# HGRN gates and samples in one stage, new sample states made in the later pass over v, eight conditioning units made in the HGRN prompt

## The diff under test

- `hgrn_samples` is gone. The output of a sample is made in `hgrn_gates` from the old state: q·f reads the old state (64 matmuls of 8 columns of queries against 128 columns of state), and the key's part is the number q·k of a sample and head times the row v, added by 8 matmuls into the same bank.
- The gates go in two halves of four heads, and the lower bound's Exp comes ahead of the Sigmoids.
- Only conditioning units 12 to 15 are made in this stage. Units 16 to 23 are made in `hgrn_prompt`, one in each of its 8 units, out of a one-slot ring; the ring of score banks goes from 4 to 3, the freed bank holds the conditioning unit.
- The new states are made in `peer_outputs` of layer 1, as those of the even mixer are in layer 0: 16 halves (a sample, 4 heads), each with a load of the old state, a broadcast load of the row v from DRAM, 8 VectorE operations and a store.

```diff
 def load_state(s, q, sp, layer, j):                       # peer_outputs, SyncE
+    if layer:
+        b, g = j // 2, j % 2
+        sp.dma_start(place[:, 0:512]..., s.io["state_hgrn_S"][0, b, 4 * g:4 * g + 4]...)
+        sp.dma_start(place[:, 512:1024], s.vrow_dram[b:b + 1, 512 * g:512 * g + 512].to_broadcast([P, 512]))
+        return
 def update_state(s, q, dve, layer, j):                    # peer_outputs, VectorE
-    if j < B:
+    if layer or j < B:
+        for h in range(4):
+            ins = v.tensor_scalar(values[:, h], values[:, h], key(h), None, ALU.mult)
+        link(ins)
+        for h in range(4):
+            ins = v.scalar_tensor_tensor(S[:, h], S[:, h], decayed(h), values[:, h], ALU.mult, ALU.add)
 def peer_outputs(s, q, layer):
-    states = STATES if layer == 0 else 0                  # now STATES (16) in both layers
...
 def hgrn_gates(s, o):
         def _(sp):
+            sp.dma_start(s.vrow_dram, o.v[0:B, TT, :]).then_inc(s.stored.sem, 16)
+            for b in range(B):
+                sp.dma_start(o.S8[:, b], s.io["state_hgrn_S"][0, b]...).then_inc(s.state_loaded[b].sem, 16)
-            for i in range(2, 10):                        # with two state loads behind each of the last four
+            for i in range(2, o.mods.count):              # count is 4
                 o.mods.load(sp, i)
         def _(pe):
-            o.mods.on_pe(pe, range(8))
+            o.mods.on_pe(pe, range(2))
+            pe.wait_ge(s.step_dve.sem, s.step_dve.at(4))
+            for h in range(CH):
+                ins = mm(ps[0:B, 5, h:h + 1], o.kq[:, h, :], s.ones[:, 0:1], start=True, stop=True)
+            for b in range(B):
+                pe.wait_ge(s.state_loaded[b].sem, s.state_loaded[b].at(16))
+                for h in range(CH):
+                    mm(out(h), o.qm[:, h, b, :], o.S8[:, b, h, :], start=b == 0 and h < 4, stop=False)
+            pe.wait_ge(s.step_dve.sem, s.step_dve.at(5))
+            for h in range(CH):
+                ins = mm(out(h), o.dk[:, h, :], o.v[:, TT, h * P:(h + 1) * P], start=False, stop=h >= 4)
+            o.mods.on_pe(pe, range(2, o.mods.count))
+            pe.wait_ge(s.step_act.sem, s.step_act.at(6))
+            for i in range(2):
+                ins = nc.tensor.transpose(ps[:, 7, i * P:(i + 1) * P], o.so[:, i, :], s.ident[:])
         def _(act):                                       # Exp, Sigmoid x2, units 0 and 1, Ln x2, then:
+            act.wait_ge(s.step_pe.sem, s.step_pe.at(2))
+            for g in range(4):
+                ins = nc.scalar.copy(o.so[some], ps[some, 6, 0:2 * P]...)
+            o.mods.on_act(act, range(2, o.mods.count))
         def _(dve):
+            for i, half in enumerate(halves):             # gates as before, on four heads at a time
+                dve.wait_ge(s.step_act.sem, s.step_act.at(2 + i))
...
+            v.tensor_copy(o.ks[:], o.k[:, :, T:N])
+            v.tensor_tensor(o.qm...[:, :, 0:B * B:B + 1], o.q[:, :, T:N], o.fs[:], ALU.mult)
+            v.tensor_tensor(o.kq[:], o.q[:, :, T:N], o.k[:, :, T:N], ALU.mult).then_inc(s.step_dve.sem, 1)
+            for i, half in enumerate(halves):             # scans, and o.dk between them
...
-def hgrn_samples(s, o):
...
 def hgrn_prompt(s, o):
-    SUBS, EXPS, SCORES, RING4 = NL + 1, NL + 2, NL - 1, 4
+    SUBS, EXPS, SCORES, RING4 = NL + 1, NL + 2, NL - 1, 3
         def _(act):                                       # in unit u, behind the copy of kT
+                o.mods.keep(act, u)
                 if u + 1 < len(units):
                     decays(u + 1)
+                o.mods.finish(act, u)
         def _(pe):                                        # in unit u, between the turned keys and the scores
+                if u:
+                    pe.wait_ge(s.mod_done.sem, s.mod_done.at(u))
+                o.mods.make(pe, u)
...                                                        # behind the scores
+                o.mods.turn(pe, u)
         def _(sp):
+            for i in range(o.mods.count):
+                o.mods.load(sp, i)
 def odd_layer(s, o):
-    o.mods = Mods(s, 1, 12, 24, s.raw[:, 0:2], None, bank_pairs(0, 1, 2, 3, 7) + [(1, 7)] + 4 * [(6, 7)])
+    o.mods = Mods(s, 1, 12, 16, s.raw[:, 0:2], None, bank_pairs(0, 1, 2, 3, 4))
...
+    o.mods = Mods(s, 1, 16, 24, wmod, rows, 8 * [(3, 3)])
     hgrn_prompt(s, o)
```

More of the change, by code:

```diff
@@ L3198, in state_place, with state_loads, state_stores, load_state @@
     return flat[:, 1024 * (j % 4):1024 * (j % 4) + 1024]
[L3201 to L3209, removed]
+def state_loads(layer, j):
+    return sum(32 if layer or i < B else 64 for i in range(j % 4, j + 1, 4))
+def state_stores(layer, j):
+    return sum(16 if layer or i < B else 32 for i in range(j % 4, j + 1, 4))
+def load_state(s, q, sp, layer, j):
     place, there = state_place(s, j), q.st_loaded[j % 4].sem
     if j >= 4:
-        sp.wait_ge(q.st_stored[j % 4].sem, q.st_stored[j % 4].at(state_stores(j - 4)))
+        sp.wait_ge(q.st_stored[j % 4].sem, q.st_stored[j % 4].at(state_stores(layer, j - 4)))
+    if layer:
+        b, g = j // 2, j % 2
+        sp.dma_start(place[:, 0:512].rearrange("p (h v) -> p h v", h=4),
+                     s.io["state_hgrn_S"][0, b, 4 * g:4 * g + 4].rearrange("h k v -> k h v")).then_inc(there, 16)
+        sp.dma_start(place[:, 512:1024], s.vrow_dram[b:b + 1, 512 * g:512 * g + 512].to_broadcast([P, 512])).then_inc(there, 16)
+        return
     if j < B:
@@ L3224, in load_state, with update_state @@
                      s.rrow_dram[b:b + 1, :, side, :].to_broadcast([64, 12, 64])).then_inc(there, 16)
-def update_state(s, q, dve, j):
+def update_state(s, q, dve, layer, j):
     v, place = s.nc.vector, state_place(s, j)
@@ L3230, in update_state @@
     kept, kept2 = (s.cols[:, 2, 64 * i:64 * i + 64].rearrange("p (i x) -> p i x", i=2) for i in range(2))
-    dve.wait_ge(q.st_loaded[j % 4].sem, q.st_loaded[j % 4].at(state_loads(j)))
-    if j < B:
+    dve.wait_ge(q.st_loaded[j % 4].sem, q.st_loaded[j % 4].at(state_loads(layer, j)))
+    if layer or j < B:
         S, values = (place[:, 512 * i:512 * i + 512].rearrange("p (h v) -> p h v", h=AH) for i in range(2))
-        at = lambda h: slice(h * B + j, h * B + j + 1)
-        for h in range(AH):
-            ins = v.tensor_scalar(values[:, h], values[:, h], kept[:, 1, at(h)], None, ALU.mult)
+        if layer:
+            first = 32 * (j % 2) + j // 2
+            key = lambda h: s.cols[:, 2, 64 + first + h * B:65 + first + h * B]
+            decayed = lambda h: s.cols[:, 2, first + h * B:first + h * B + 1]
+        else:
+            key = lambda h: kept[:, 1, h * B + j:h * B + j + 1]
+            decayed = lambda h: kept[:, 0, h * B + j:h * B + j + 1]
+        for h in range(4):
+            ins = v.tensor_scalar(values[:, h], values[:, h], key(h), None, ALU.mult)
         link(ins)
-        for h in range(AH):
-            ins = v.scalar_tensor_tensor(S[:, h], S[:, h], kept[:, 0, at(h)], values[:, h], ALU.mult, ALU.add)
+        for h in range(4):
+            ins = v.scalar_tensor_tensor(S[:, h], S[:, h], decayed(h), values[:, h], ALU.mult, ALU.add)
         ins.then_inc(q.st_done.sem, 1)
@@ L3250, in update_state, with store_state @@
     ins.then_inc(q.st_done.sem, 1)
-def store_state(s, q, sp, j):
+def store_state(s, q, sp, layer, j):
     place, away = state_place(s, j), q.st_stored[j % 4].sem
     sp.wait_ge(q.st_done.sem, q.st_done.at(j + 1))
+    if layer:
+        b, g = j // 2, j % 2
+        sp.dma_start(s.out[15][0, b, 4 * g:4 * g + 4].rearrange("h k v -> k h v"),
+                     place[:, 0:512].rearrange("p (h v) -> p h v", h=4)).then_inc(away, 16)
+        return
     if j < B:
@@ L3289, in _ @@
                     load_hidden(s, q, sp, n)
-                for j in range(states):
+                for j in range(STATES):
                     if n == STATE_FIRST + STATE_STEP * j:
-                        load_state(s, q, sp, j)
+                        load_state(s, q, sp, layer, j)
                     if n == STATE_FIRST + STATE_STEP * j + 6:
-                        store_state(s, q, sp, j)
-            for j in range(max(0, states - 4), states):
-                sp.wait_ge(q.st_stored[j % 4].sem, q.st_stored[j % 4].at(state_stores(j)))
+                        store_state(s, q, sp, layer, j)
+            for j in range(STATES - 4, STATES):
+                sp.wait_ge(q.st_stored[j % 4].sem, q.st_stored[j % 4].at(state_stores(layer, j)))
         @block.scalar
@@ L3302, in _ @@
                 high_w(s, q, act, n)
-            for j in range(max(0, states - 4), states):
-                act.wait_ge(q.st_stored[j % 4].sem, q.st_stored[j % 4].at(state_stores(j)))
+            for j in range(STATES - 4, STATES):
+                act.wait_ge(q.st_stored[j % 4].sem, q.st_stored[j % 4].at(state_stores(layer, j)))
             if layer < LAYERS - 1:
@@ L3322, in _ @@
                 gate_rows(s, q, dve, n)
-                for j in range(states):
```

(108 more changed lines are left out.)

## The program it belongs to

```python
mod = (sc @ ada_w[l] + ada_b[l])[:, None, :]          # 1024 x 6144 weights a layer
sh1, sc1, g1, sh2, sc2, g2 = jnp.split(mod, 6, axis=-1)
...
q = silu(q);  f = lb + (1 - lb) * sigmoid(f);  k = 1 - f
# a sample (T = 1), for every head:
S_new = f[:, None] * S + k[:, None] * v[None, :]      # hgrn_S of the samples
o     = q @ S_new
# the prompt: the same recurrence over 512 tokens, from a state of zero, in chunks
...
# PEER: hidden = gelu(u_tab @ x) * gate for all experts, out = hidden @ v_tab   (here as dense passes over u and v)
```

## Baseline

| what | before |
|---|---|
| median of the runs | 4439.86 us |
| the profiled execution: its time, its span in the trace | 4445.99 us, 4444.3 us |
| TensorE busy in the span | 4198.5 us (94%) |
| VectorE busy | 2883.9 us (65%) |
| ScalarE busy | 2001.1 us (45%) |
| GpSimd busy | 1369.8 us (31%) |
| DMA, mean over the span | 160 GB/s |

### Profiler output for the unedited kernel

The page is one execution under the profiler, slowest core; times in us unless marked ns, Lnnn a source line. Parts: engine busy times, 40 slices in busy tenths (PEclk is TensorE's granted clock), DMA queues, the critical chain, the costliest instruction groups (busy, mean ns, idle before and its releaser), DMA issues. The chain is left out here.

```text
span 4444.3 us, 66734 instructions
## 1 busy us (share of the span) xinstructions
PE 4198.5 (94%) x25940; PEld 3552.5 (80%) x25940; DVE 2883.9 (65%) x4775; ACT 2001.1 (45%) x4181; POOL 1369.8 (31%) x614
## 2 busy tenths in 40 slices
PE   8976889999999999999999877999999999999998
PEld 7954888888887878888879666888888787888887
DVE  4275656988665457667753387698876554666665
ACT  3222323488877622222232233338888782222222
POOL 0000003333443444444430000233345434444443
PEclk9978999999999999999999888999999999999999
DMA  5252045466786765666622512536679666555553
GB/s 179 89 151 74 13 113 101 110 173 186 203 246 188 200 213 207 218 219 207 212 92 86 157 53 53 98 96 172 178 185 264 192 179 213 200 188 195 200 188 116
DMA packets 575788, 711.72 MB, mean 160 GB/s; under 512 B 71545, under 2 KB 478706, under 8 KB 554994
## 3 DMA queue, kind: packets, MB, share of 16 engines
q1 hardware_dynamic: 567876, 689.86, 51.8%
q0 software_dynamic: 4608, 16.78, 1.2%
q10 hardware_dynamic: 2990, 0.82, 0.1%
HBM read 557.83 MB, written 145.08 MB: 158 GB/s over the span
## 5 line engine op out<-in xcount | busy, mean ns | idle before, releaser
L2984 PE MATMUL ps<-h_parts,u_parts 128*128 128x512 f32 x6144 | 1441.6, 391 | 6.5 <-PEq L2418 6.5
L2984 PEld LDWEIGHTS ps<-h_parts,u_parts 128*128 128x128 f32 x6144 | 1145.0, 189 | 236.9 <-POOL u_parts L2371 7.0
L3344 PE MATMUL ps<-w_parts,v_parts 128*128 128x512 f32 x4080 | 938.8, 389 | 0.0
L2371 POOL TENSOR_TENSOR u_parts<-u_turned,u_parts 128x1024 fp32r<-128x1024 f32 x256 | 616.8, 2409 | 928.9 <-ACT u_parts L2366 928.9
L3344 PEld LDWEIGHTS ps<-w_parts,v_parts 128*128 128x128 f32 x4080 | 765.8, 188 | 159.0
L3344 PE MATMUL ps<-first_w,first_v 128*128 128x512 f32 x2064 | 485.2, 391 | 6.6 <-PEq L2908 6.6
L2358 DVE STREAM_TRANSPOSE u_turned<-u_rows 128x1024 f32<-128x1024 f32 x256 | 317.6, 1241 | 259.5 <-POOL u_parts L2371 144.6
L3344 PEld LDWEIGHTS ps<-first_w,first_v 128*128 128x128 f32 x2064 | 389.5, 189 | 88.7 <-issue 7.4
L2893 ACT ACTIVATE onehots<-onehots,choice 128x128 fp32r<-128x128 f32 x1024 | 327.6, 398 | 2.1 <-DVE onehots L2866 2.1
L2897 ACT ACTIVATE onehots<-onehots,choice 128x128 fp32r<-128x128 f32 x1024 | 325.7, 393 | 0.0
L2866 DVE TENSOR_TENSOR onehots<-ps,choice 128x1024 fp32r<-128x1024 f32 x256 | 306.6, 1212 | 0.1
(11 more groups left out here) (636 smaller groups left out, 5820.3 us busy)
## 6 DMA issues: line engine op xcount, KB each, us to landing
u_rows<-in_peer_u_dram SPq DMA_DIRECT2D x1024, 128.0 KB, 3.6
u_rows<-in_peer_v_dram SPq DMA_DIRECT2D x86, 1024.0 KB, 4.9
hidden_tiles<-hidden SPq DMA_DIRECT2D x256, 256.0 KB, 2.4
gate_matrices<-h SPq DMA_DIRECT2D x64, 1024.0 KB, 6.2
gates<-gate_matrices SPq DMA_DIRECT2D x32, 2048.0 KB, 8.0
u_turned<-hidden_tiles SPq DMA_DIRECT2D x256, 256.0 KB, 3.6
arena<-in_ada_w_dram SPq DMA_DIRECT2D x48, 1024.0 KB, 6.6
v_rows<-in_peer_v_dram SPq DMA_DIRECT2D x42, 1024.0 KB, 4.9
```

Of the source, the lines that this page charges most:

```text
L2371: s.nc.gpsimd.tensor_tensor(q.uTs[:, (n + 1) % 3, 1], q.uT[:, n % 2], q.uTs[:, (n + 1) % 3, 0].bitcast(F32), ALU.subtract).then_inc(q.u_re ...
L2984: ins = mm(ps[:, n % 2, :], q.uTs[:, (n + 1) % 3, wp, k, :], q.hs[:, xp, k, 0:T], start=k == 0 and (wp, xp) == (0, 0), stop=k == DT - 1 an ...
L3344: ins = nc.tensor.matmul(ps[:, o, :], q.vs[n % 3][:, vp, o * P:(o + 1) * P], q.ws[n % 3][:, wp], start=n == 0 and (vp, wp) == (0, 0), stop ...
```

## Expected

The prediction took transfers to bound the gates, a serial VectorE, TensorE and conditioning round the samples, and VectorE the prompt. Its sum was 4,440 - 40 (merged stage) + 2 (prompt) = 4,402 us, range 4,390 to 4,417.

## On the chip

Run time went down by 1.0%.

The changed kernel takes 4389.25 us (median; 4386.23 to 4392.62), the kernel before 4438.19 us over all its runs of that comparison: ratio 0.9895, 95% interval 0.9878 to 0.9912, which is 39 to 54 us less. One of the four runs of the kernel before took 7862.59 us; the ratio leaves it out. The median lies 13 us under the forecast of 4402 and 0.75 us under the lower end of its range.

A forecast was written before the change was run, and what follows sets the result against it.

The forecast's parts named there:

- The merged stage is no longer bound by its transfers: Merged gates and samples stage: loading some 6 MB takes 22 us at 275 GB/s and no longer bounds the stage.
- a path of 43 us: Merged stage: gates ready at 16 us, state reads 18 us, the rest 9 us; 43 us instead of 83, gain 40.
- the state reads: Merged stage, TensorE: 64 reads, 1.92 us per sample at full clock, twice that at the lower; about 18 us for eight.
- a clock that rises early in the reads: Merged stage: the 18 us for the state reads held if the clock, down at 0.58, rises early in them.
- The start: Merged stage: VectorE has the gates some 16 us after the stage's start, as before.
- The 9 us behind the reads: Merged stage, after the state reads: key-query term, two conditioning units, copies and transposes, an estimated 9 us.
- The prompt: allowed 2 us: Prompt stage: about 1.1 us of TensorE conditioning work per unit beside VectorE's 16 us; 2 us allowed for the stage.
- TensorE's slack, 36 us over the stage: Prompt stage: TensorE has 36 us of slack beside VectorE, so moved conditioning work was allowed only 2 us.
- TensorE waiting out each load: Prompt, one-slot ring: eight waits of 6.6 us, 53 us, would give 4,453 us; slower by over 2% had chance 0.02.
- The pass over v: Second pass over v: the moved state updates cost nothing, as sixteen such updates ran under first-layer matmuls without idle time.

## Looking back

### Why the prediction was right in kind and too small in size

**The main cause.** The time fell because the odd layer's gates and samples, two stages of 82.9 us together, became one of 27.2 us, while the places that took over the moved work paid 2.8 us (prompt) and nothing that shows (pass over v). Two bounds had to go at once (one trace for each row):

| conditioning units | sample states | gates + samples | prompt | sum |
|---|---|---|---|---|
| in the stage | updated in the stage (before) | 82.9 us | 142.1 us | 225.0 us |
| eight in the prompt | updated in the stage | 63.4 us | 148.5 us | 211.9 us |
| in the stage | updated in the pass over v | 58.5 us | 142.2 us | 200.7 us |
| eight in the prompt | updated in the pass over v (after) | 27.2 us | 144.9 us | 172.1 us |

Moving the units alone gives 13 us and moving the states alone 24 us; both give 53, some 16 more than the sum. Of the 16, 3.6 lie in the prompt, whose program is the same in the second row and the last. The ratios of the whole kernels say the same less sharply: 0.32% and 0.45% for the halves, 1.05% for both. With the units alone gone, TensorE's round of samples stays (3.8 us each: broadcast of v 1.98, read 1.91, without idle time). In the kernel before, these two were the bulk of TensorE's work in the samples stage, busy 39.4 of its 42 us:

```profile
L3557 PE MATMUL ps<-arena,sel 128*128 128x512 f32 x32 | 18.4, 712 | 7.7 <-PEq L3482 7.7
L3564 PE MATMUL ps<-arena 128*8 128x128 f32 x128 | 15.1, 273 | 0.0
```

The changed kernel has no such broadcasts: the state update took its 18.4 us of them out of this part, and the reads went from 15.1 us to 5.8. With the states alone gone, the loads stay (58.5 us at 253 GB/s). Only together does nothing long remain.

**"The merged stage is no longer bound by its transfers": wrong.** The forecast took 22 us for 6 MB at 275 GB/s and a path of 43 us over it. The DMA share in the stage is 0.89, and the last thing to arrive is the last conditioning load, 24.1 us after the start; TensorE waited 1.56 us for it, after VectorE's scans had ended at 23.4 us. The estimate of the transfers was right; the path beside it was not. It was wrong by little: without that wait the stage would be 1.6 us shorter (an estimate from the wait), and with reads as long as forecast nothing waited for a load.

**The term that was mis-sized: the state reads, 18 us forecast, 5.83 us measured.** The price was the row of the kernel before, 1.92 us for the eight heads of a sample. There all heads wrote to the same 8 partitions of PSUM. The change writes head h to a group of 32 partitions chosen by h modulo 4 (`ps[CW * (h % 4):CW * (h % 4) + B, ...]`, CW being 32; the diff ahead of the prediction leaves this line out), and the matmuls of four heads then run at the same time. At the lower clock, 1.2 GHz, 80 of them ran in 4 us where 20 ran with all heads in one group; one by itself takes 421 ns in both. With all outputs put back into one group, and the copies and transposes that follow them, the reads took 16.32 us, the stage 37.4 us and the kernel 4399.09 us, close to the forecast of 4402. The forecast had also allowed for a clock that rises early in the reads. It rose 4.5 us after their start (2515.4 to 2519.9), when two thirds of them had started: they were short at the lower clock already. The Trainium skill ("TensorE: Matmul & The Clock Gate", section "Part 3: Packing small matmuls — row/col tiling") states that outputs in different 32-partition groups run concurrently, 2.38 times as fast with three groups. The traces agree that they do, with 80 / 20 = 4 times for four groups at the same clock.

**The smaller terms.** The start was forecast at 16 us and took 14.4: VectorE began on the gates 4.8 us after the start instead of 7.4, as the gates go in halves and the Exp comes first; neither was tried alone. The 9 us behind the reads took 6.5. Of the forecast 43 us, 27 were left.

**The prompt: allowed 2 us, took 2.8.** VectorE's period from one unit to the next grew from 15.97 us (2633.49 to 2649.46 in the kernel before) to 16.69 us in most units, since the first masked score now waits for scores that come behind the conditioning matmuls. The rows are of the kernel after:

```profile
2573.92 1.12 DVE L3678 SCALAR_TENSOR_TENSOR arena<-arena,ps 128x128 f32<-128x128 f32 x4
2576.93 0.74 DVE L3671 COPY_PREDICATED arena<-arena,ps 128x512 f32<-128x512 uint32 x1 [0.63 <-PE ps L3736]
...
2590.61 1.11 DVE L3678 SCALAR_TENSOR_TENSOR arena<-arena,ps 128x128 f32<-128x128 f32 x4
```

But the conditioning matmuls stand in every unit, and the wait does not. It comes where the clock had fallen for a while. These windows go from one first masked score to the next, two of the kernel after and one of the kernel before:

```profile
2610.32:2627.03 16.71, 14.48 (x121) 12.64 (x121) 16.07 (x42) 7.33 (x15) 0.00 (x0) 0.90 0.20 63
2627.03:2643.03 16.00, 13.76 (x129) 12.00 (x130) 15.99 (x42) 6.60 (x14) 0.00 (x0) 1.00 0.26 87
2635.79:2651.77 15.98, 12.17 (x97) 11.07 (x96) 15.98 (x44) 6.63 (x13) 0.00 (x0) 0.89 0.01 2
```

With the granted clock at 1.00 the unit kept its 16.0 us, conditioning matmuls and all; at 0.90 it took 16.7; the kernel before took 15.98 at 0.89. So what was left of TensorE's slack, 36 us over the stage, covered the conditioning work or a stretch at the lower clock, but not both in one unit. In three traces with units in the prompt the stage took 144.9, 146.6 and 148.5 us, without them 142.1 and 142.2; the two longer ones each have a unit of 18.0 us, at a granted clock of 0.81. So 2.8 us is the least of three, and the allowance of 2 was a little short. The way in which the forecast would have come out slower, TensorE waiting out each load because one slot holds it (53 us), did not come: TensorE waited for no load in the prompt, as a load lands in about 6 us and a unit lasts 16.

**The pass over v: right.** VectorE is 35 us busier in the last stretch (501.9 us against 466.4), and from the prompt's end to the end of the kernel it is 1715.9 us against 1715.8. With the eight units moved and the states updated as before, the same part took 1713.6 us without the new updates, so the two traces without them differ by 2.2 us and those with them (1715.9 in all three) lie no higher than the slower: no cost shows.

### What to carry to other kernels

Price a moved instruction by a row only if its operands and its place in PSUM stay the same: four heads in different 32-partition groups ran in the time of one, 80 matmuls in 4 us against 20 at the same clock. Compare two such times only at the same granted clock. Where two neighbouring stages have different bounds (here loads, then TensorE's round of broadcasts and reads), a change to one of them leaves the other; look for what removes both, and ask of each half alone what then ends last. Work that leaves such a stage is cheap where the bounding engine has long to go and the mover has little, but it is read per unit of that stage, in the order of its instructions and at the lower clock too, not from the busy share.

### What the runs showed of the hardware

The conditioning matmuls (L708, 16 rows of the trace) took 1.07 us in one part of a stage and 1.94 us in another, as the granted clock stood at its higher or lower level (2.4 and 1.2 GHz). With all twelve units in the merged stage they took 1.07 us directly behind the 6 us of reads, and 1.93 us from 2526 us on, after waits for loads of 1.06 and 2.34 us; the stage's granted clock was 0.61 on average, against 0.73 in the changed kernel. In a round of two such units the transfers ran at 354 GB/s for 5.5 us and at 80 for 1.4 us, while the slots waited for matmuls of 1.93 us. What the stage's 58.5 us would be at the higher clock was not tried.

The matmuls of the state reads (L3524) came every 213 ns at the lower clock and every 109 ns at the higher when all heads wrote to one group of partitions, and four at a time in the same steps when they wrote to four groups.

The state loads alone moved 290 GB/s (2507 to 2516 us of the kernel after, rows of 512 bytes), the conditioning loads that followed 351 GB/s (2517.5 to 2522 us, rows of 1 KB).
